# Attention over two heads in another order, and high and low values as one 256-column matmul

## The chip, the cores and the metric

The kernel runs on one core of a Trainium2 chip. The metric is device time in microseconds of one execution, as the median of several runs.

## What is computed

A transformer block over 2048 latent tokens of width 1024 with 256 context tokens: modulated RMS norm, multi-head latent attention, a residual, a second norm, and a mixture of 32 experts. The attention is what matters here. Queries, keys and values of each of 8 heads are unfolded from low-rank latents, the 2048 latent queries attend to all 2304 keys:

```python
s = (jnp.einsum('bqhd,bkhd->bhqk', qn, kn_) + jnp.einsum('bqhd,bkd->bhqk', qr, kr_)) * scale
return jnp.einsum('bhqk,bkhd->bqhd', softmax_f32(s, v_.dtype), v_)
```

All of it is float32. The kernel gets near that with pairs of float16 values: a number is kept as a high and a low half, and a product is taken as high x high, high x low and low x high.

## The kernel before

Five parts follow each other, each a block of per-engine programs: `project` (latents), `attend`, `route`, `experts`, `combine`. Only `project`'s end, `attend` and the buffers that both share are touched.

`attend` loops over 8 heads. A head has three kinds of fills, which TensorE makes in two banks in turn (`tb`, in the trace `attend_tp`): 4 chunks of 512 queries (`qT`), 5 chunks of keys (`kT`; four of 512, one of 256) and 5 chunks of values (`v`). For each chunk ScalarE copies the high half out of the bank (L880), VectorE then forms the low half (L956) and frees the bank. The head's weights come in float32 (`w_raw`, and `w_o_raw` for the output matrix), loaded by GpSimd (L846, L848), and are split by ScalarE (L884, L885) and VectorE (L963).

Then come 16 turns of 128 queries, in a loop over `i` with `par` 0 and 1. In a turn TensorE computes `scores(h, i, par)`: 5 matmuls for each of 5 chunks of keys (L1084 to L1088, 25 in all). VectorE takes each chunk's maximum (L981), then the maximum of these, negated and scaled (L985, L987). ScalarE takes exp in three pieces (L902), each of which frees a part of the score banks, and writes the high halves of the probabilities (L909). GpSimd subtracts the low halves (L859), and SyncE issues two DMA transposes (L813). Two turns later TensorE runs `output`: for each of 18 key tiles three matmuls of 128 columns (L98 to L100 of `three_pass`, 54 in all) into `o_ps`. VectorE scales the result by the inverse row sum (L1000), SyncE stores it (L820).

Each engine takes its instructions strictly in the order in which its program is written, and waits on semaphores. The waits that the prediction speaks of: `scores` waits for exp of the turn before (`s_free`); the first fill of a head for the split weights (`w_ready`); a fill for its bank (`b_free`); the products of a loop turn for all value fills of the head (`b_free` again); a maximum for its chunk of scores (`s_full`).

Around a change of head, TensorE's order is: query fills, key fills, scores(h, 0, 0), products of turn 14 of the head before, scores(h, 0, 1), products of turn 15, all five value fills, and then the loop with scores(h, 1, 0).

## Time and profile before

| | us |
|---|---|
| runs: median (lowest, highest), 3 runs | 2796.16 (2793.77, 2796.41) |
| profiled execution | 2789.14 |
| its span, first to last instruction | 2787.4 |
| TensorE busy in the span | 2478.0 (89%) |
| VectorE, ScalarE, GpSimd busy | 1590.0, 1467.1, 1117.5 |

Busy shares are averages over parts with different limits, so the stage is read by itself. In a row of the timeline the first number is the start in us from the span's start, the second the duration; then engine, line of the kernel, operation, output <- inputs, shapes and a count; in brackets, how long the engine had been idle and what ended that. A matmul's end is modelled, so two that follow each other at full rate overlap in the rows, and a wait of TensorE shows some tenths of a us short.

### The profile page before, as it was taken

What the parts mean: (1) busy time and instruction counts of PE and PEld (TensorE: products, weight loads), DVE (VectorE), ACT (ScalarE), POOL (GpSimd) and SP (SyncE); (2) the same over time, 40 slices, a digit from 0 to 9 for tenths busy, and PEclk for the clock granted to TensorE, in tenths of its full rate; (3) what the DMA queues carried; (4) which work ended last, traced back from release to release, by engine and by line L of the source; (5) the groups of instructions that cost most, each with busy time, mean ns of one, the idle gap of its engine ahead of it and who ended that gap; (6) DMA issues with size and microseconds to landing.
All of it is one profiled execution on the core that took longest, in us unless ns stands there. A gap on an engine that the chain in (4) does not pass through costs nothing. (4 is left out here: it accounts for less than half of the span.)

```text
span 2787.4 us, 60855 instructions
## 1 busy us (share of the span) xinstructions
PE 2478.0 (89%) x20997; PEld 1505.2 (54%) x20998; DVE 1590.0 (57%) x2751; ACT 1467.1 (53%) x2197; POOL 1117.5 (40%) x737
## 2 busy tenths in 40 slices
PE   6889869999999999999999969993899999999991
PEld 2455436666666666666666635552445555455451
DVE  3566635454544545454444435655787777876773
ACT  3566536565564656555655612332666555655653
POOL 0000025455454536454554500012475555555551
PEclk9999989999999999999999979995999999999996
DMA  7222128677685858676775863334999899997967
GB/s 255 91 91 91 45 65 157 115 153 143 123 160 109 157 110 159 120 149 116 138 148 107 161 195 134 121 115 161 342 325 342 261 291 305 319 322 227 318 199 267
DMA packets 767094, 502.17 MB, mean 180 GB/s; under 512 B 622482, under 2 KB 640570, under 8 KB 766992
## 3 DMA queue, kind: packets, MB, share of 16 engines
q1 hardware_dynamic: 742544, 458.17, 60.6%
q0 software_dynamic: 24496, 43.30, 6.9%
q8 instruction: 31, 0.51, 0.1%
q14 instruction: 23, 0.19, 0.0%
HBM read 303.82 MB, written 56.74 MB: 129 GB/s over the span
## 5 line engine op out<-in xcount | busy, mean ns | idle before, releaser
L859 POOL TENSOR_TENSOR attend_split<-attend_prob,attend_split 128x1024 f16<-128x1024 f32 (+1 forms) x256 | 601.6, 2371 | 572.7 <-ACT attend_split L909 572.7
L902 ACT ACTIVATE attend_prob<-attend_s_ps,attend_neg_max 128x1024 f32<-128x1024 f32 (+1 forms) x384 | 342.8, 896 | 418.4 <-DVE attend_neg_max L987 418.4
L981 DVE TENSOR_REDUCE attend_mx<-attend_s_ps 128x1 f32<-128x512 f32 (+1 forms) x640 | 395.1, 636 | 194.6 <-PE attend_s_ps L1088 179.8
L98 PE MATMUL attend_o_ps<-attend_v,attend_pT 128*128 128x128 f16 x2304 | 394.1, 220 | 7.7 <-DMA attend_pT<-attend_split 7.1
L100 PE MATMUL attend_o_ps<-attend_v,attend_pT 128*128 128x128 f16 x2304 | 394.2, 220 | 0.0
L99 PE MATMUL attend_o_ps<-attend_v,attend_pT 128*128 128x128 f16 x2304 | 394.1, 220 | 0.0
L909 ACT ACTIVATE attend_split<-attend_prob 128x1024 f16<-128x1024 f32 (+1 forms) x256 | 297.2, 1161 | 4.1
L2106 PE MATMUL experts_gu_ps<-gate_up_hi,experts_xThi 128*64 128x512 f16 x1280 | 256.3, 387 | 46.3 <-DVE gate_up_lo L1792 33.6
L2106 PE MATMUL experts_gu_ps<-gate_up_lo,experts_xThi 128*64 128x512 f16 x1280 | 255.2, 385 | 0.0
L2106 PE MATMUL experts_gu_ps<-gate_up_hi,experts_xTlo 128*64 128x512 f16 x1280 | 254.8, 384 | 0.0
L1940 POOL DMA_INDIRECT x<-experts_y_out,experts_target x80 | 194.8, 2435 | 139.5 <-DVE experts_y_out L2044 110.2
L1084 PE MATMUL attend_s_ps<-attend_kThi,attend_qThi 128*128 128x512 f16 (+1 forms) x640 | 229.5, 359 | 22.3 <-ACT attend_prob L902 13.5
L1792 DVE SCALAR_TENSOR_TENSOR gate_up_lo<-shared,gate_up_hi 128x2048 f16<-128x2048 f32 x96 | 218.5, 2288 | 40.4 <-ACT gate_up_hi L1786 40.3
L98 PEld LDWEIGHTS attend_o_ps<-attend_v,attend_pT 128*128 128x128 f16 x2304 | 225.6, 98 | 9.9 <-DMA attend_pT<-attend_split 4.6
L1087 PE MATMUL attend_s_ps<-krT_hi,qrT 128*128 128x512 f16 (+1 forms) x640 | 229.6, 359 | 0.0
L1086 PE MATMUL attend_s_ps<-attend_kThi,attend_qTlo 128*128 128x512 f16 (+1 forms) x640 | 229.6, 359 | 0.0
L1085 PE MATMUL attend_s_ps<-attend_kTlo,attend_qThi 128*128 128x512 f16 (+1 forms) x640 | 229.5, 359 | 0.0
L1088 PE MATMUL attend_s_ps<-krT_lo,qrT 128*128 128x512 f16 (+1 forms) x640 | 229.4, 358 | 0.0
L99 PEld LDWEIGHTS attend_o_ps<-attend_v,attend_pT 128*128 128x128 f16 x2304 | 225.6, 98 | 1.4
L100 PEld LDWEIGHTS attend_o_ps<-attend_v,attend_pT 128*128 128x128 f16 x2304 | 225.6, 98 | 0.0
L1000 DVE TENSOR_SCALAR attend_o_out<-attend_o_ps,attend_inv 128x128 f32<-128x128 f32 x128 | 44.9, 351 | 292.1 <-PE attend_o_ps L100 290.9
L1935 POOL DMA_INDIRECT experts_xe<-h,experts_source x83 | 153.5, 1849 | 104.7 <-issue 54.2
(285 smaller groups left out, 4941.2 us busy)
## 6 DMA issues: line engine op xcount, KB each, us to landing
shared<-in_w_up SPq DMA_DIRECT2D x64, 1024.0 KB, 7.8
down_raw<-in_w_down SPq DMA_DIRECT2D x64, 1024.0 KB, 9.4
shared<-in_w_gate SPq DMA_DIRECT2D x32, 1024.0 KB, 6.5
gate_raw<-in_w_gate SPq DMA_DIRECT2D x32, 1024.0 KB, 6.4
shared<-in_mod_w SPq DMA_DIRECT2D x8, 2048.0 KB, 8.1
project_x_t<-in_xc SPq DMA_DIRECT2D x9, 1024.0 KB, 8.5
attn<-attend_o_out SPq DMA_DIRECT2D x128, 64.0 KB, 1.6
gate_up_hi<-attn SPq DMA_DIRECT2D x16, 512.0 KB, 3.9
```

The lines of the kernel that those rows point to most:

```text
L98: pe.matmul(out, lhs[0], rhs[0], start=first, stop=False)
L99: pe.matmul(out, lhs[0], rhs[1], start=False, stop=False)
L100: return pe.matmul(out, lhs[1], rhs[0], start=False, stop=last)
L859: pool.tensor_tensor(split[part][par][:, 1, :], prob[:, cols[part][0]:cols[part][1]], split[part][par][:, 0, :], ALU.subtract).then_inc(lo ...
L902: act.activation(prob[:, k0:k1], row[:, k0:k1], ACT.Exp, bias=neg_max[:, 1:2], scale=SOFTMAX_SCALE, accum_out=rsum[:, n:n + 1]).then_inc(s ...
L909: act.activation(split[part][par][:, 0, :], prob[:, cols[part][0]:cols[part][1]], ACT.Copy).then_inc(hi_ready[part], 1)
L981: step.did(dve.tensor_reduce(mx[:, c:c + 1], s_ps[:, c, 0:SB[c][1]], AX.X, ALU.max))
L1084: pe.matmul(out, qT[0][:, q], kT[0][:, keys], start=True, stop=False)
L1085: pe.matmul(out, qT[0][:, q], kT[1][:, keys], start=False, stop=False)
L1086: pe.matmul(out, qT[1][:, q], kT[0][:, keys], start=False, stop=False)
L1087: pe.matmul(out, r, krT[0][:, keys], start=False, stop=False)
L2106: ins = pe.matmul(gu_ps[lanes[h], :], xT[rows][:, c, :], keep["gate_up"][low][:, par, k, :, h * HALF_FF:(h + 1) * HALF_FF], start=(c == 0 ...
```

## The change

1. `three_pass` in `output` becomes two matmuls per key tile: the high probabilities against high and low values side by side (256 columns, into 256 columns of `o_ps`), then the low probabilities against the high values (128 columns, added to the first half). VectorE's output becomes two instructions, the second of which adds the two halves and waits for the first.
2. The products of turns 14 and 15 of a head move: the first between the query and key fills of the next head, the second behind the key fills. SyncE's two stores move ahead of the next head's transposes with them.
3. The value fills are cut in two: chunks 0 and 1 follow scores(h, 0, 0), chunks 2 to 4 follow scores(h, 0, 1). ScalarE fills 0 to 2 after turn 0 and 3, 4 after turn 1.
4. The split of the next head's weights moves from behind the value fills into turns (1, 0) and (1, 1), and the split of `w_o` is apart from that of the others. GpSimd's load for the head after next moves behind two pairs of turns.
5. `w_raw` is allocated ahead of `project`, and head 0's three weight loads are issued by GpSimd inside `project`.

```diff
+        @block.gpsimd
+        def _(pool):
+            pool.wait_ge(w_ready, 3)
+            load_head(pool, io, keep["w_raw"], 0, keep["w_raw_in"])
...
+def load_head(pool, io, w_raw, h, loaded):
+    for dst, src, k in ((w_raw[:, 0:RC, :], io["w_uq"], RC), (w_raw[:, RC:RC + KC, :], io["w_uk"], KC),
+                        (w_raw[:, RC + KC:RC + 2 * KC, :], io["w_uv"], KC)):
+        src = src[ds(h, 1)] if not isinstance(h, int) else src[h:h + 1]
+        pool.dma_start(dst, src.rearrange("a (k p) n -> p (a k) n", p=P)).then_inc(loaded, 16)
...
             def head(h, first=False):
+                if not first:
+                    for par in range(2):
+                        store(h - 1, NT - 2 + par, par)
                 for par in range(2):
                     turn(h, 0, par)
-                    if not first:
-                        store(h - 1, NT - 2 + par, par)
...
             with pool.Fori(0, HEADS - 2) as h:
                 low_halves(h * HALF_NT)
+                low_halves(h * HALF_NT + 1)
                 wait_alone(pool, w_ready, 2 * h + 4, pool_passed)
                 load(h + 2)
-                with pool.Fori(1, HALF_NT) as i:
+                with pool.Fori(2, HALF_NT) as i:
...
             def head(h, first=False, last=False):
                 queries_keys(h)
-                for par in range(2):
-                    step(h, 0, par, first=first)
-                values(h)
+                if first:
+                    split_w_o(h)
+                step(h, 0, 0, first=first)
+                values(h, 0, 3)
+                step(h, 0, 1, first=first)
+                values(h, 3, NS)
                 if not last:
                     split_weights(h + 1)
-                with act.Fori(1, HALF_NT) as i:
+                step(h, 1, 0)
+                if not last:
+                    split_w_o(h + 1)
+                step(h, 1, 1)
+                with act.Fori(2, HALF_NT) as i:
...
-                dve.tensor_scalar(o_out[:, par, :], o_ps[:, 0:VD], inv[:, 2 * par + 1:2 * par + 2], None, ALU.mult).then_inc(o_ready, 1)
+                scale = inv[:, 2 * par + 1:2 * par + 2]
+                dve.tensor_scalar(o_out[:, par, :], o_ps[:, VD:2 * VD], scale, None, ALU.mult).then_inc(low_ready, 1)
+                dve.wait_ge(low_ready, st + 1)
+                dve.scalar_tensor_tensor(out=o_out[:, par, :], in0=o_ps[:, 0:VD], scalar=scale, in1=o_out[:, par, :],
+                                         op0=ALU.mult, op1=ALU.add).then_inc(o_ready, 1)
...
                 for c in range(QB):
                     wait_bank(n + c)
...
+                if not first:
+                    output(h, 0, 0)
                 for c, (k0, w) in enumerate(SB):
                     wait_bank(n + QB + c)
...
-                        ins = three_pass(pe, o_ps[:, 0:VD], [pT[part][par][:, a * n + j, :] for a in range(2)],
-                                         [v[:, key, a, :] for a in range(2)], key == 0, key == KT - 1)
+                        pe.matmul(o_ps[:, 0:2 * VD], pT[part][par][:, j, :], v[:, key, :, :].rearrange("p a n -> p (a n)"),
+                                  start=(key == 0), stop=False)
+                        ins = pe.matmul(o_ps[:, 0:VD], pT[part][par][:, n + j, :], v[:, key, 0, :], start=False, stop=(key == KT - 1))
...
             def head(h, first=False):
-                queries_keys(h)
-                for par in range(2):
-                    scores(h, 0, par)
-                    if not first:
-                        output(h, 0, par)
-                values(h)
+                queries_keys(h, first)
+                if not first:
+                    output(h, 0, 1)
+                scores(h, 0, 0)
+                values(h, 0, 2)
+                scores(h, 0, 1)
+                values(h, 2, NS)
```

Where the order changes, on VectorE at the value fills of the first head. In the rows, L956 (L986 in the change) is the pass over a filled bank, `attend_mx` a chunk's maximum, `attend_neg_max` the turn's, `attend_inv` the inverse row sum, `attend_w_hlo` and `shared` the split weights. Before:

```order
L981 TENSOR_REDUCE attend_mx<-attend_s_ps 128x1 [waits attend_s_full]
L991 TENSOR_REDUCE attend_inv<-attend_rsum 128x1 [waits attend_s_free]
L993 RECIPROCAL attend_inv<-attend_inv 128x1 [waits attend_max_step]
L981 TENSOR_REDUCE attend_mx<-attend_s_ps 128x1 [waits attend_s_full] x4
L985 TENSOR_REDUCE attend_neg_max<-attend_mx 128x1 [waits attend_max_step]
L987 TENSOR_SCALAR attend_neg_max<-attend_neg_max 128x1 [waits attend_max_step]
L956 SCALAR_TENSOR_TENSOR attend_v<-attend_tp,attend_v 128x4x128 [waits attend_b_copied] x4
L956 SCALAR_TENSOR_TENSOR attend_v<-attend_tp,attend_v 128x2x128 [waits attend_b_copied]
L963 SCALAR_TENSOR_TENSOR attend_w_hlo<-attend_w_raw,attend_w_hhi 128x1024 [waits attend_w_hi]
L963 SCALAR_TENSOR_TENSOR shared<-attend_w_o_raw,shared 128x1024
```

The same place in the change:

```order
L986 SCALAR_TENSOR_TENSOR attend_v<-attend_tp,attend_v 128x4x128 [waits attend_b_copied] x2
L1019 TENSOR_REDUCE attend_mx<-attend_s_ps 128x1 [waits attend_s_full]
L1029 TENSOR_REDUCE attend_inv<-attend_rsum 128x1 [waits attend_s_free]
L1031 RECIPROCAL attend_inv<-attend_inv 128x1 [waits attend_max_step]
L1019 TENSOR_REDUCE attend_mx<-attend_s_ps 128x1 [waits attend_s_full] x4
L1023 TENSOR_REDUCE attend_neg_max<-attend_mx 128x1 [waits attend_max_step]
L1025 TENSOR_SCALAR attend_neg_max<-attend_neg_max 128x1 [waits attend_max_step]
L986 SCALAR_TENSOR_TENSOR attend_v<-attend_tp,attend_v 128x4x128 [waits attend_b_copied] x2
L986 SCALAR_TENSOR_TENSOR attend_v<-attend_tp,attend_v 128x2x128 [waits attend_b_copied]
```

Two of the five value passes moved ahead of the maxima of turn 1, three stayed behind them, and the two weight splits left this place.

VectorE at the start of the last head, before (`attend_o_out` is the scaled output):

```order
L956 SCALAR_TENSOR_TENSOR attend_qTlo<-attend_tp,attend_qThi 128x512 [waits attend_b_copied] x4
L956 SCALAR_TENSOR_TENSOR attend_kTlo<-attend_tp,attend_kThi 128x512 [waits attend_b_copied] x4
L956 SCALAR_TENSOR_TENSOR attend_kTlo<-attend_tp,attend_kThi 128x256 [waits attend_b_copied]
L981 TENSOR_REDUCE attend_mx<-attend_s_ps 128x1 [waits attend_s_full]
L991 TENSOR_REDUCE attend_inv<-attend_rsum 128x1 [waits attend_s_free]
L993 RECIPROCAL attend_inv<-attend_inv 128x1 [waits attend_max_step]
L981 TENSOR_REDUCE attend_mx<-attend_s_ps 128x1 [waits attend_s_full] x4
L985 TENSOR_REDUCE attend_neg_max<-attend_mx 128x1 [waits attend_max_step]
L987 TENSOR_SCALAR attend_neg_max<-attend_neg_max 128x1 [waits attend_max_step]
L1000 TENSOR_SCALAR attend_o_out<-attend_o_ps,attend_inv 128x128 [waits attend_o_stored0,attend_inv_ready,attend_o_full]
```

And in the change:

```order
L986 SCALAR_TENSOR_TENSOR attend_qTlo<-attend_tp,attend_qThi 128x512 [waits attend_b_copied] x4
L1029 TENSOR_REDUCE attend_inv<-attend_rsum 128x1 [waits attend_s_free]
L1031 RECIPROCAL attend_inv<-attend_inv 128x1 [waits attend_max_step]
L1039 TENSOR_SCALAR attend_o_out<-attend_o_ps,attend_inv 128x128 [waits attend_o_stored0,attend_inv_ready,attend_o_full]
L1041 SCALAR_TENSOR_TENSOR attend_o_out<-attend_o_ps,attend_inv,attend_o_out 128x128 [waits attend_low_ready]
L986 SCALAR_TENSOR_TENSOR attend_kTlo<-attend_tp,attend_kThi 128x512 [waits attend_b_copied] x4
L986 SCALAR_TENSOR_TENSOR attend_kTlo<-attend_tp,attend_kThi 128x256 [waits attend_b_copied]
L1039 TENSOR_SCALAR attend_o_out<-attend_o_ps,attend_inv 128x128 [waits attend_o_stored1,attend_inv_ready,attend_o_full]
L1041 SCALAR_TENSOR_TENSOR attend_o_out<-attend_o_ps,attend_inv,attend_o_out 128x128 [waits attend_low_ready]
```

Both outputs of the head before moved ahead of the first maxima, one in front of the key passes and one behind them, and each is two rows now.

## Rows read from the trace of the kernel before

**Rows 1.** The page's first line: span and instructions

```profile
span 2787.4 us, 60855 instructions
```

**Rows 2.** Busy time by stretch: PE, PEld, DVE, ACT, POOL, clock, DMA share, GB/s

```profile
59.50:77.00 17.50, 17.50 (x103) 9.99 (x102) 10.58 (x19) 8.85 (x26) 0.00 (x0) 1.00 0.00 0
500.00:1616.00 1116.00, 1078.01 (x10515) 728.81 (x10511) 534.55 (x1265) 640.05 (x1038) 558.87 (x252) 1.00 0.70 135
```

**Rows 3.** Timeline of TensorE over a steady turn in head 3

```profile
907.23 0.38 PE L1084 MATMUL attend_s_ps<-attend_kThi,attend_qThi 128*128 128x512 f16 x1
...
911.55 0.27 PE L1084 MATMUL attend_s_ps<-attend_kThi,attend_qThi 128*128 128x256 f16 x1
...
912.09 0.22 PE L98 MATMUL attend_o_ps<-attend_v,attend_pT 128*128 128x128 f16 x1
...
915.11 0.38 PE L1084 MATMUL attend_s_ps<-attend_kThi,attend_qThi 128*128 128x512 f16 x1
```

**Rows 4.** Timeline: VectorE in the projection, then the start of attention

```profile
56.88 2.29 DVE L460 SCALAR_TENSOR_TENSOR project_w_qrlo<-qrT,project_w_qrhi 128x2048 f16<-128x2048 f32 x1 [1.11 <-ACT project_w_qrhi L294]
...
355.28 1.28 ACT L873 ACT_TABLE_LOAD   x1 [1.48 <-PEq L106]
362.10 1.06 ACT L884 ACTIVATE attend_w_hhi<-attend_w_raw 128x1024 f16<-128x1024 f32 x1 [5.54 <-DMA attend_w_o_raw<-in_w_o]
...
364.14 1.23 DVE L963 SCALAR_TENSOR_TENSOR attend_w_hlo<-attend_w_raw,attend_w_hhi 128x1024 f16<-128x1024 f32 x1 [9.43 <-ACT shared L885]
...
366.56 0.61 PE L98 MATMUL attend_tp<-cqT_hi,attend_w_hhi 128*128 128x512 f16 x1 [14.14 <-DVE shared L963]
```

**Rows 5.** Timeline of TensorE in head 0: its waits

```profile
386.37 0.38 PE L1084 MATMUL attend_s_ps<-attend_kThi,attend_qThi 128*128 128x512 f16 x1 [1.18 <-DVE attend_kTlo L956]
...
393.58 0.39 PE L1084 MATMUL attend_s_ps<-attend_kThi,attend_qThi 128*128 128x512 f16 x1 [2.19 <-ACT attend_prob L902]
...
407.50 0.29 PE L98 MATMUL attend_tp<-attend_w_hhi,ckvT_hi 128*128 128x128 f16 x1 [4.52 <-DVE attend_v L956]
...
422.12 0.39 PE L1084 MATMUL attend_s_ps<-attend_kThi,attend_qThi 128*128 128x512 f16 x1 [1.59 <-ACT attend_prob L902]
```

**Rows 6.** Timeline of TensorE from head 4 to head 5: its waits

```profile
1004.04 0.39 PE L1084 MATMUL attend_s_ps<-attend_kThi,attend_qThi 128*128 128x512 f16 x1 [1.08 <-DVE attend_kTlo L956]
...
1024.15 0.23 PE L98 MATMUL attend_tp<-attend_w_hhi,ckvT_hi 128*128 128x128 f16 x1 [1.50 <-DVE attend_v L956]
...
1037.41 0.39 PE L1084 MATMUL attend_s_ps<-attend_kThi,attend_qThi 128*128 128x512 f16 x1 [1.61 <-ACT attend_prob L902]
...
1157.86 0.39 PE L1084 MATMUL attend_s_ps<-attend_kThi,attend_qThi 128*128 128x512 f16 x1 [1.09 <-DVE attend_kTlo L956]
```

**Rows 7.** Timeline of VectorE: a steady turn's output and next maximum

```profile
907.59 0.35 DVE L1000 TENSOR_SCALAR attend_o_out<-attend_o_ps,attend_inv 128x128 f32<-128x128 f32 x1 [2.32 <-PE attend_o_ps L100]
908.51 0.69 DVE L981 TENSOR_REDUCE attend_mx<-attend_s_ps 128x1 f32<-128x512 f32 x1 [0.57 <-PE attend_s_ps L1088]
```

**Rows 8.** Timeline of ScalarE and VectorE at the start of head 4

```profile
1010.01 1.12 ACT L902 ACTIVATE attend_prob<-attend_s_ps,attend_neg_max 128x1024 f32<-128x1024 f32 x1 [6.63 <-DVE attend_neg_max L987]
...
1022.79 1.06 ACT L880 ACTIVATE attend_v<-attend_tp 128x512 f16<-128x512 f32 x2
...
1023.40 1.29 DVE L956 SCALAR_TENSOR_TENSOR attend_v<-attend_tp,attend_v 128x512 f16<-128x512 f32 x2 [2.89 <-ACT attend_v L880]
...
1027.67 1.13 DVE L956 SCALAR_TENSOR_TENSOR attend_v<-attend_tp,attend_v 128x512 f16<-128x512 f32 x2 [0.65 <-ACT attend_v L880]
...
1032.54 0.68 DVE L981 TENSOR_REDUCE attend_mx<-attend_s_ps 128x1 f32<-128x512 f32 x1
...
1036.05 1.11 ACT L902 ACTIVATE attend_prob<-attend_s_ps,attend_neg_max 128x1024 f32<-128x1024 f32 x1 [5.82 <-DVE attend_neg_max L987]
```

**Rows 9.** Busy time in the 2.5 us behind two gaps of TensorE

```profile
393.58:396.08 2.50, 2.50 (x7) 0.94 (x8) 0.41 (x1) 2.47 (x6) 0.24 (x1) 0.56 0.03 7
...
2086.88:2089.38 2.50, 2.50 (x12) 1.30 (x14) 2.50 (x2) 1.99 (x2) 1.52 (x2) 0.50 1.08 316
```

More of the change, by code:

```diff
@@ L841, in _, with load_o, load @@
         def _(pool):
[L842 to L846 removed]
+            def load_o(h):
                 rows = ds(h * P, P) if not isinstance(h, int) else slice(h * P, h * P + P)
                 pool.dma_start(w_o_raw[:, :], io["w_o"][rows, :]).then_inc(w_in, 16)
[L850 removed]
+            def load(h):
+                load_head(pool, io, w_raw, h, w_in)
+                load_o(h)
+            load_o(0)
             for part in range(2):
@@ L892, in queries_keys, with values @@
                     fill(n + QB + c, tb[(QB + c) % 2], kT[0][:, k0:k0 + w], w, 1 / WS)
-            def values(h):
-                for c, (k0, w) in enumerate(SB):
+            def values(h, c0, c1):
+                for c in range(c0, c1):
+                    w = SB[c][1]
                     fill(FILLS * h + QKF + c, tb[(QKF + c) % 2], v[:, c * KPB:c * KPB + w // P, 0, :], w, 1 / WS)
@@ L972, in queries_keys, with values @@
                     fill(n + QB + c, tb[(QB + c) % 2], kT[0][:, s], kT[1][:, s], w, 1 / WS)
-            def values(h):
-                for c, (k0, w) in enumerate(SB):
+            def values(h, c0, c1):
+                for c in range(c0, c1):
+                    w = SB[c][1]
                     s = slice(c * KPB, c * KPB + w // P)
@@ L1011, in step_of @@
                 row_max()
-                if out:
+                if between:
+                    between(h + 1)
+                if not (isinstance(i, int) and i == 0):
                     output(h * HALF_NT + i - 1, par)
             def head(h, first=False, last=False):
-                queries_keys(h)
-                step_of(h, 0, 0, old=not first, out=not first)
-                step_of(h, 0, 1, out=not first)
-                values(h)
-                if not last:
-                    split_weights(h + 1)
-                with dve.Fori(1, HALF_NT) as i:
-                    step.enter((i - 1) * (2 * STEP), 2 * STEP)
+                queries_keys(h, first)
+                if first:
+                    split_w_o(h)
+                else:
+                    output(h * HALF_NT - 1, 1)
+                step_of(h, 0, 0)
+                values(h, 0, 2)
+                step_of(h, 0, 1)
+                values(h, 2, NS)
+                step_of(h, 1, 0, None if last else split_weights)
+                step_of(h, 1, 1, None if last else split_w_o)
+                with dve.Fori(2, HALF_NT) as i:
+                    step.enter((i - 2) * (2 * STEP), 2 * STEP)
                     for par in range(2):
                         step_of(h, i, par)
-                step.leave(HALF_NT - 1)
+                step.leave(HALF_NT - 2)
             split_weights(0)
@@ L1062, in queries_keys, with values @@
                     ins.then_inc(b_full, 1)
-            def values(h):
+            def values(h, c0, c1):
                 n = FILLS * h + QKF
-                for c, (k0, w) in enumerate(SB):
+                for c in range(c0, c1):
+                    k0, w = SB[c]
                     wait_bank(n + c)
```

45 lines of the change are left out of this document (27 added, 18 removed).

## The prediction

> **What bounds the kernel now.** I read the page's span line first [rows 1], then busy time by stretch, then TensorE in order of time. The change touches only the attention stage (about 358 to 1616 us of a 2787.4 us span) and the last stretch of the projection before it. In that stage TensorE was busy for 1078 of 1116 us at a granted clock of 1.00 [rows 2]. The steady turn shows why nothing else matters there: scores start at 907.23, products with the values at 912.09, the next scores at 915.11, with no gap between matmuls [rows 3]. A turn is therefore 7.88 us of pure TensorE issue, and the stage loses time only where TensorE stands still: at its start [rows 4], inside head 0 [rows 5], and once between each two heads [rows 6]. So I cost the change on TensorE's queue, and use the other engines only to find when they release it.
>
> **The merged product.** Per 128 keys, three 128-column matmuls become one of 256 columns and one of 128. The columns stay 384; what goes is one matmul with its weight load, 18 x 128 = 2304 of them. From [rows 3], 20 score matmuls of 512 columns take 907.23 to 911.55, 0.216 us each, and 54 products of 128 columns take 912.09 to 915.11, 0.0559 each. A straight line through both has a slope of 0.417 ns per column and leaves 2.6 ns per matmul whatever its width. It puts a 256-column matmul at 0.109; the five score matmuls of 256 columns take 911.55 to 912.09, 0.108 each, so the line holds. Gain: 2304 x 2.6 ns = **6.0 us**. Bounds: nothing (if the 256-column form with accumulation is slower by that much) to 9 us (with 0.108). Weight loads don't come into it, since products already follow each other at 0.0559 with a new load for each.
>
> The Trainium skill (TensorE: Matmul & The Clock Gate, section "Back-to-back issue gap") gives about 81 ns per matmul for a sustained stream of weight load and matmul at 128 columns, and says that both set the spacing. The row contradicts it here: 55.9 ns in exactly such a stream. By the page a turn's products would last 54 x 81 ns = 4.4 us, where the row has 3.02, and dropping a load would be worth far more; I go by the row, and keep the page's case as a rival.
>
> **The second output instruction.** VectorE now takes the 256-column result in two steps, with a wait on its own first step. The old one lasted 0.35 and began 0.36 after the products ended at 907.23; the next maximum began at 908.51, after 0.57 of idle time [rows 7]. The new instruction is not in this trace. Below, it costs what the old one did, 0.35; above, 0.69, half of the 1.29 that two 512-wide scalar_tensor_tensor took [rows 8]. I take 0.35, being 128 wide, plus 0.04 for the handover: 907.59 + 0.74 = 908.33, before 908.51. With 0.69 it ends at 908.67, 0.16 late, which the wait for the next chunk swallows. In the loop it is therefore free. Its cover is VectorE's idle time; without it, it would be up to 0.4 x 128 = 50 us. Only the very last output has no cover: **0.4 us** lost. SyncE's store of each output starts as much later, with two turns to spare. The transposes that stand behind it in SyncE's queue wait for GpSimd anyway.
>
> **The start.** At present TensorE waits 14.14 us for head 0's weights: ScalarE loads its table at 355.28, waits for the last of four loads, copies at 362.10, VectorE begins at 364.14, TensorE at 366.56 [rows 4]. With three of the loads issued by GpSimd inside the projection, and the wait for w_o gone from this chain, what is left is the table load (355.28 + 1.28 = 356.56), one copy of 1.06 and one VectorE pass of 1.23 with two handovers of 0.04: TensorE starts at about 358.95. Gain: **7.6 us**. GpSimd's three issues hide in the projection: VectorE's pass over the third weight, which they wait for, ends at 56.88 + 2.29 = 59.2 [rows 4], and from 59.5 to 77 the DMA share was 0.00 [rows 2]. Without that cover they would cost a few us at most. TensorE's first matmul after the wait lasts 0.61, where 0.38 is usual in the loop [rows 3, 4]: it runs at 1.2 GHz. I expect the same after 6.5 us, so no gain there.
>
> **Between two heads, walked.** The products of the last two turns of a head now stand between the query and the key fills, and behind the key fills. Before, a head takes 1157.86 - 1004.04 = 153.82 us [rows 6]. Its matmuls need 16 x 7.88 + 72 x 0.216 + 6 x 0.109 + 108 x 0.0559 = 148.32. So TensorE stands for 5.50 us per head; the three waits shown are 1.08, 1.50 and 1.61, each 0.16 short since a matmul's recorded end is later than the next one's possible start, and two bank waits of 0.28 are below the limit of the view. Now the new order, on the clock of the end of scores(h, 0, 0):
>
> - Key fills: the query banks drain during the first product, the wait for the last key fill hides under the second. Left are two bank waits of 0.28: 0.56.
> - exp of turn 0 starts 1.10 later (1004.04 + 4.86 to 1010.01), and ScalarE is free for the first value fills 4.91 after that (1022.79 less 1010.01 + 7.88). VectorE follows after 0.61 and takes 1.29 for two [rows 8]: done at 7.9.
> - TensorE meanwhile does value chunks 0 and 1 (48 x 0.0559), scores(h, 0, 1) from 2.68 to 7.54, chunks 2 and 3 to 10.22. Chunk 4 needs chunk 2's bank, whose VectorE pass is queued behind the five maxima of turn 1. These start at 7.9, and exp follows 3.51 later (1032.54 to 1036.05): 11.4. Chunk 2's pass ends at 12.1. **Stall 1.93.**
> - Chunk 4 ends at 12.82, scores(h, 1, 0) at 17.68; its first chunk is free 1.36 after exp's start (1036.05 to 1037.41), at 12.78, just in time. ScalarE fills chunks 3 and 4 only after turn 1, at 16.3; VectorE needs 0.61 and 1.13 more: 18.07. The first product of the loop waits for all value fills. **Stall 0.45.** It ends at 21.1.
> - The maxima of turn 2 are queued behind those fills: 18.07 + 3.51 + 1.36 = 22.94. **Stall 1.86** for scores(h, 1, 1). The weight split, which made this wait in the old order, now hides in it.
>
> Sum 4.80 against 5.50: **0.70 us** per boundary, 4.2 over six. The seventh, into the last head, had no weight split and so no third wait (1.61 + 0.16): there 3.73 becomes 4.80, 1.1 lost. Net **3.1 us**. The edit thus removes the waits of the key fills and makes one in the value fills.
>
> **Head 0** has the same new order without the two early products. Before, from its first scores to scores(0, 1, 1): 386.37 to 422.12, 35.75 us, with waits of 2.19, 4.52 and 1.59 [rows 5]. By the walk it is 4.86 + 22.94 = 27.80. The split of w_o that moves ahead of the first maximum (about 1.2 us) catches up while chunks arrive every 1.08. Gain: **7.95 us**, 3.3 of it lost now to the lower clock after the 2.19 and the 4.52.
>
> **The sum.** 6.0 + 7.6 + 3.1 + 7.95 - 0.4 = 24.3 us. Against the profiled execution (2789.14 us, of which the span is 2787.4) that is 2764.8. The median of the runs shown is 2796.16, 7.0 above that execution, so I carry the difference over: **2771.9 us**.
>
> **Rivals.**
> 1. *The stalls pull the clock down.* Six of the eighteen gaps between 2.0 and 2.2 us in this trace were followed by a granted clock at the lower level: after 2.19 us at 393.58 it read 0.56, after 2.03 at 2086.88 it read 0.50 [rows 9]. After the waits of 1.5 and 1.6 us between heads it never fell: the stage reads 1.00 throughout [rows 2]. My stalls would show as 1.77 and 1.70, just under. If VectorE's passes are 0.4 us longer than I take, both fall at every boundary: the turn after 393.58 lost about 1.7 us, so 16 x (1.7 + 0.4) = 34 us more, **2806 us**, slower. Against it: a low clock during scores(h, 1, 0) is partly hidden, since VectorE is late there anyway. Chance 0.05.
> 2. *Only some of that*, one stall per head longer and at the lower clock: 8 x (1.7 + 0.5) = 18, **2790 us**, about no change. Chance 0.10.
> 3. *The merged matmul saves nothing*: **2778 us**. Chance 0.06.
> 4. *The waits between heads mostly vanish*, if ScalarE or VectorE releases earlier than the walk says: half of 8 x 4.8, **2753 us**. Chance 0.10.
> 5. *A weight load is worth far more than 2.6 ns*, so that the products shrink until exp binds: TensorE could start the next scores 1.10 + 1.36 = 2.46 after the last ones, 0.56 below the products' 3.02. That is at most 0.56 x 128 = 72 us for the merge instead of 6.0, **2706 us**. This is the page's case above, and the row speaks against it. Chance 0.02.
>
> **How the numbers follow.** The forecast (2764 to 2780) has 0.67. The range reaches down to rival 4 and up to rival 2: 2754 to 2789. A measurement of this kernel can tell some 0.2%, 5.6 us, from no change. Faster by more: the forecast, rivals 3, 4 and 5 and a little of 2, 0.87; within: 0.08; slower: 0.05.
>
> **What would show it.** A steady turn of 7.83 us with the merged pair at 0.164 to 0.165; TensorE's first matmul of the stage some 6.5 us after the last of the projection; per head three waits of about 1.8, 0.3 and 1.7 us, the first at value chunk 4, none at the first scores; a head of about 152.4 us. I am wrong if a second-step output delays the maxima in the loop, if the waits exceed 2 us and rows read a granted clock of 0.5 behind them, or if the first matmul comes later than 360 us.

## The result and the profile after

The median of 20 runs is **2787.89 us** against 2794.36 for the kernel before, measured beside it: a ratio of 0.9974, 95% interval 0.9967 to 0.9982, or 6.5 us less. Forecast were 2771.9 us and a gain of 24.3. The sign held, the size did not: a quarter of the gain came. The trace says the same on one execution: the span fell from 2787.4 [rows 1] to 2785.1 us, and the matmul that opens the next stage starts 4.94 us sooner, at 1616.68 instead of 1621.62.

The page's first line after, and the group of the 256-column matmuls with what ended the waits ahead of them (19.1 us of 22.8 are waits for the transposed probabilities):

```profile
span 2785.1 us, 56277 instructions
...
L1152 PE MATMUL attend_o_ps<-attend_v,attend_pT 128*128 128x256 f16 x2304 | 399.3, 275 | 22.8 <-DMA attend_pT<-attend_split 19.1 <-DVE attend_v L986 2.6 <-DVE attend_o_out L1041 1.0
```

What the prediction said of single places is there. The steady turn, TensorE's timeline (start, duration, engine and line, operation): first product, scores, next first product, next scores. It answers to [rows 3].

```profile
906.07 0.27 PE L1152 MATMUL attend_o_ps<-attend_v,attend_pT 128*128 128x256 f16 x1
906.17 0.22 PE L1154 MATMUL attend_o_ps<-attend_v,attend_pT 128*128 128x128 f16 x1
906.23 0.27 PE L1152 MATMUL attend_o_ps<-attend_v,attend_pT 128*128 128x256 f16 x1
...
909.03 0.38 PE L1136 MATMUL attend_s_ps<-attend_kThi,attend_qThi 128*128 128x512 f16 x1
...
913.90 0.27 PE L1152 MATMUL attend_o_ps<-attend_v,attend_pT 128*128 128x256 f16 x1
...
916.87 0.38 PE L1136 MATMUL attend_s_ps<-attend_kThi,attend_qThi 128*128 128x512 f16 x1
```

From 909.03 to 916.87 is a turn of 7.84 (forecast 7.83); 18 pairs take 2.97, so 0.165 each. VectorE's two output instructions beside the next maximum answer to [rows 7]:

```profile
909.42 0.35 DVE L1039 TENSOR_SCALAR attend_o_out<-attend_o_ps,attend_inv 128x128 f32<-128x128 f32 x1 [2.30 <-PE attend_o_ps L1154]
909.81 0.35 DVE L1041 SCALAR_TENSOR_TENSOR attend_o_out<-attend_o_ps,attend_inv,attend_o_out 128x128 f32<-128x128 f32 x1
910.32 0.69 DVE L1019 TENSOR_REDUCE attend_mx<-attend_s_ps 128x1 f32<-128x512 f32 x1 [0.15 <-PE attend_s_ps L1140]
```

The second one takes 0.35, and 0.15 us of idle time are left: free, as said. Now the start, head 0 and the change from head 4 to head 5, TensorE's waits in brackets. This answers to [rows 4 to 6].

```profile
358.70 0.61 PE L98 MATMUL attend_tp<-cqT_hi,attend_w_hhi 128*128 128x512 f16 x1 [6.52 <-DVE attend_w_hlo L991]
...
395.67 0.23 PE L98 MATMUL attend_tp<-attend_w_hhi,ckvT_hi 128*128 128x128 f16 x1 [1.53 <-DVE attend_v L986]
406.34 0.39 PE L1136 MATMUL attend_s_ps<-attend_kThi,attend_qThi 128*128 128x512 f16 x1 [1.35 <-ACT attend_prob L925]
430.82 0.28 PE L1152 MATMUL attend_o_ps<-attend_v,attend_pT 128*128 128x256 f16 x1 [2.47 <-DMA attend_pT<-attend_split]
...
1019.10 0.23 PE L98 MATMUL attend_tp<-attend_w_hhi,ckvT_hi 128*128 128x128 f16 x1 [1.60 <-DVE attend_v L986]
1029.78 0.39 PE L1136 MATMUL attend_s_ps<-attend_kThi,attend_qThi 128*128 128x512 f16 x1 [1.51 <-ACT attend_prob L925]
1054.63 0.28 PE L1152 MATMUL attend_o_ps<-attend_v,attend_pT 128*128 128x256 f16 x1 [2.83 <-DMA attend_pT<-attend_split]
1175.87 0.23 PE L98 MATMUL attend_tp<-attend_w_hhi,ckvT_hi 128*128 128x128 f16 x1 [1.60 <-DVE attend_v L986]
```

The wait for head 0's weights is 6.52 instead of 14.14; the waits between heads stand where the walk put them, with 1.60 and 1.51 us. But the rows at 430.82 and 1054.63 are new. In each of heads 0 to 5, and in no other, the products of turn 3, part 2, wait 2.22 to 2.98 us for their transposes: 15.2 us together. From value chunk 4 to value chunk 4, a head now lasts 154.48 to 156.92 us, and only the last pair, with nothing left to load, 152.00.

What stands there? The queues of SyncE and GpSimd at the wait of head 1 (586.98), and the share of the DMA engines from 570 to 600 us, 0.75 us a digit; under it GpSimd's queue with packets, MB and the time that its packets took as a share of 16 engines; then the last load with KB and us from issue to landing, the second transpose of turn 3 (issued at 576.91), and a second transpose of a steady turn (issued at 923.31):

```profile
574.38 6.98 SPq L827 DMA_TRANSPOSE attend_pT<-attend_split  x2
576.75 0.78 POOL L737 DMA_DIRECT2D w_raw<-in_w_uq  x1
...
578.93 0.55 POOL L859 DMA_DIRECT2D attend_w_o_raw<-in_w_o  x1
...
582.83 7.15 SPq L827 DMA_TRANSPOSE attend_pT<-attend_split  x2
```

```profile
DMA  9949933599867999997999999999529999999400
...
q0 software_dynamic: 320, 1.05, 15.1%
...
attend_w_o_raw<-in_w_o POOLq DMA_DIRECT2D x1, 512.0 KB, 8.0
...
attend_pT<-attend_split SPq DMA_TRANSPOSE x1, 10.0
...
attend_pT<-attend_split SPq DMA_TRANSPOSE x1, 4.9
```

In the digit row, 9 is 90% or more. The pairs of transposes are those of turn 3 and turn 4. The four loads are issued from 576.75 on, the first of them 0.16 us ahead of turn 3's second transpose, and the DMA engines are then busy nearly without a break until the wait is over. Two transposes take 6.98 and 7.15 us by SyncE's queue, where 5.6 is usual. And that second transpose, for which TensorE waits, lands 10.0 us after its issue, where 4.9 is usual: 576.91 + 10.0 is the end of the wait. In the kernel before, the same four were issued at the change from head 4 to head 5 like this (GpSimd's timeline, then the DMA share from 1025 to 1055):

```profile
1033.37 0.77 POOL L846 DMA_DIRECT2D attend_w_raw<-in_w_uq  x1 [7.36 <-DVE shared L963]
...
1035.54 0.55 POOL L848 DMA_DIRECT2D attend_w_o_raw<-in_w_o  x1
```

```profile
DMA  9999999500000788584000019999999703999999
...
attend_w_o_raw<-in_w_o POOLq DMA_DIRECT2D x1, 512.0 KB, 4.0
```

There the loads lie between two stretches of zeros: they are the whole traffic, w_o lands 4.0 us after its issue instead of 8.0, and no transpose is in flight. The new order waits one pair of turns longer before it loads, and that pair is where the transposes of the new head already run.

Behind five of the six waits the clock fell too. Busy time of PE, PEld, DVE, ACT and POOL, clock, DMA share and GB/s in the 4 us behind the second wait (2.23 us) and the third (2.22 us):

```profile
586.98:590.98 4.00, 4.00 (x25) 2.58 (x26) 0.70 (x2) 2.35 (x4) 3.11 (x2) 0.65 1.15 230
743.14:747.14 4.00, 4.00 (x31) 2.63 (x32) 1.62 (x5) 2.37 (x4) 3.09 (x2) 1.00 1.15 230
```

0.65 is a mix of the two levels, 1.2 and 2.4 GHz; 1.00 is 2.4 GHz throughout. The head with the third wait is the one of 154.48 us: it lost its wait alone. The others lost some 1.7 us more each, what the prediction's first rival had put on a fall [rows 9].

### The profile page after: what moved, and what is told of

Read it like the earlier page. It is cut to its first block and busy times, and to the rows that moved or that the text cites. A ratio compares the mean times of both kernels' runs of the same rounds, so it can differ in the third digit from the quotient of the medians.

```text
span 2785.1 us, 56277 instructions
## 1 busy us (share of the span) xinstructions
PE 2478.9 (89%) x18693; PEld 1474.6 (53%) x18694; DVE 1634.5 (59%) x2879; ACT 1466.0 (53%) x2197; POOL 1108.1 (40%) x737
## 5 line engine op out<-in xcount | busy, mean ns | idle before, releaser
L1152 PE MATMUL attend_o_ps<-attend_v,attend_pT 128*128 128x256 f16 x2304 | 399.3, 275 | 22.8 <-DMA attend_pT<-attend_split 19.1
L1154 PE MATMUL attend_o_ps<-attend_v,attend_pT 128*128 128x128 f16 x2304 | 391.9, 220 | 0.0
L1152 PEld LDWEIGHTS attend_o_ps<-attend_v,attend_pT 128*128 128x128 f16 x2304 | 226.7, 98 | 55.3 <-DMA attend_pT<-attend_split 18.1
L1154 PEld LDWEIGHTS attend_o_ps<-attend_v,attend_pT 128*128 128x128 f16 x2304 | 226.9, 98 | 2.1
L1840 ACT ACTIVATE gate_up_hi<-shared 128x2048 f16<-128x2048 f32 x96 | 181.1, 1902 | 18.3 <-DMA shared<-in_w_gate 16.7
L2064 ACT ACTIVATE experts_act_g<-experts_gu_ps 128x256 f32<-128x256 f32 x80 | 30.7, 384 | 224.0 <-PE experts_gu_ps L2160 224.0
```

What stands on the lines that cost most here:

```text
L1152: pe.matmul(o_ps[:, 0:2 * VD], pT[part][par][:, j, :], v[:, key, :, :].rearrange("p a n -> p (a n)"), start=(key == 0), stop=False)
L1154: ins = pe.matmul(o_ps[:, 0:VD], pT[part][par][:, n + j, :], v[:, key, 0, :], start=False, stop=(key == KT - 1))
```

## The experiments

Theory A: the moved 1 MB per head makes the transposes late. Rival B: GpSimd, held up for 2.75 us by issuing, is late with the low halves. (The rows above already speak against it: the transpose that was late had been issued by 576.91, so its low halves were there, and it was late in landing.) Rival C: the new order bunches the transposes, whatever is loaded. All times below are medians, with the ratio to the kernel before, run beside it, in brackets; that kernel's own medians were 2791.4 to 2794.5, so differences between experiments are good to some 3 us.

**1. The loads cut to one row each**

```diff
-                load(h + 2)
+                load_small(h + 2)
...
+            def load_small(h):
+                for dst, src in ((w_raw[0:1, 0:1, :], io["w_uq"]), (w_raw[0:1, RC:RC + 1, :], io["w_uk"]),
+                                 (w_raw[0:1, RC + KC:RC + KC + 1, :], io["w_uv"])):
...
```

> The changed kernel with GpSimd's four loads for head h+2 cut to one row each (0.5 or 4 KB instead of 128 or 512 KB); their place in GpSimd's queue and their number stay. The weights of heads 2 to 7 are left out by this. Theory A (the loads' bytes, 1 MB per head, now land in the middle of back-to-back transposes and delay pT): the wait of 2.2 to 3.0 us in the products of turn (2,1) goes in all six heads, the five heads that read 154.48 to 156.92 us read 152.0 as the last pair does (20.7 us together), head 0 loses its own wait of some 2.5, so about 2765 us in all, 23 below the changed kernel. Rival B (GpSimd is held up by issuing four transfers, 2.75 us in its queue, so the low halves come late): the issues stay, so the wait stays, about 2788. Rival C (the transposes are bunched behind the boundary by the new order itself, whatever is loaded): the wait stays, about 2788.

This kernel leaves out nearly all of the weights of heads 2 to 7, so what it computes differs from there on. 2803.62 us (1.0026), and yet theory A's: the attention stage lost all six waits. TensorE at the value chunks of heads 1 and 2:

```profile
550.81 0.23 PE L98 MATMUL attend_tp<-attend_w_hhi,ckvT_hi 128*128 128x128 f16 x1 [1.60 <-DVE attend_v L995]
561.48 0.39 PE L1145 MATMUL attend_s_ps<-attend_kThi,attend_qThi 128*128 128x512 f16 x1 [1.51 <-ACT attend_prob L934]
702.88 0.23 PE L98 MATMUL attend_tp<-attend_w_hhi,ckvT_hi 128*128 128x128 f16 x1 [1.60 <-DVE attend_v L995]
```

A head lasts 152.07 us. From the stage's first matmul to the end of its last scores it is 1210.97 us, against 1235.63 in the changed kernel: 24.66 less. The total isn't comparable, which the expectation had overlooked: the expert matmuls number 1344 per kind where they were 1280, presumably because other attention results send tokens to other experts. Rivals B and C fall, since the issues (still 1.98 us of GpSimd's queue) and the order stayed.

**2. The loads, whole, behind the last low half of a head**

```diff
-                low_halves(h * HALF_NT + 1)
+                with pool.Fori(1, HALF_NT) as i:
+                    low_halves(h * HALF_NT + i)
                 wait_alone(pool, w_ready, 2 * h + 4, pool_passed)
                 load(h + 2)
-                with pool.Fori(2, HALF_NT) as i:
-                    low_halves(h * HALF_NT + i)
```

> The changed kernel with all four loads for head h+2 moved behind the last low half of head h, whole and computing the same: they then land while TensorE makes the next head's queries, when only the last turn's two transposes are in flight and nobody waits for these before the key fills are done. Theory A (the place of the 1 MB against the transposes): as with the small loads, heads of 152.0 us, about 2765 us. Rival B (GpSimd's issuing): also about 2765, since GpSimd has nothing else to do there. Rival C (the order itself bunches the transposes): the wait in turn (2,1) stays, about 2788. If the loads delay the last turn's transposes by more than the query and key fills last, a new wait stands ahead of the second output product instead, and the gain is smaller by it.

**2763.03 us** (0.9889, 0.9875 to 0.9903), 2 us under what was expected and 24.9 under the changed kernel. It beats both kernels. TensorE at the same places, then the DMA share from 505 to 535 us, where the loads of head 2 now lie:

```profile
547.42 0.23 PE L98 MATMUL attend_tp<-attend_w_hhi,ckvT_hi 128*128 128x128 f16 x1 [1.60 <-DVE attend_v L985]
558.09 0.39 PE L1135 MATMUL attend_s_ps<-attend_kThi,attend_qThi 128*128 128x512 f16 x1 [1.50 <-ACT attend_prob L924]
699.49 0.23 PE L98 MATMUL attend_tp<-attend_w_hhi,ckvT_hi 128*128 128x128 f16 x1 [1.60 <-DVE attend_v L985]
```

```profile
DMA  9999990991599887999999499400000000000200
...
attend_w_o_raw<-in_w_o POOLq DMA_DIRECT2D x1, 512.0 KB, 8.1
```

The loads collide here as well, with the last turn's transposes (w_o lands after 8.1 us, the second transpose after 10.3), but TensorE has the query fills to do, and nobody waits. So it is not the contention that costs, but who waits behind it. Theory A stands.

**3. The old kernel with the late place**

```diff
                 low_halves(h * HALF_NT)
+                low_halves(h * HALF_NT + 1)
                 wait_alone(pool, w_ready, 2 * h + 4, pool_passed)
                 load(h + 2)
-                with pool.Fori(1, HALF_NT) as i:
+                with pool.Fori(2, HALF_NT) as i:
```

> The kernel before with one edit: its four loads for head h+2 stand behind the low halves of the second pair of turns, where the changed kernel has them, instead of the first. Theory A: the old order pays for that place too, a wait of 2 to 3 us for pT per head in heads 0 to 5, so 6 x 2.2 to 6 x 4.1 = 13 to 25 us more, 2807 to 2819. Rival C (the new order is what bunches the transposes): no such wait, 2794.

2813.88 us (1.0070, 1.0057 to 1.0083): 19.4 more, in the middle of theory A's range. The wait appears in the old order too, in heads 0 to 5 (the first two here):

```profile
448.06 0.23 PE L98 MATMUL attend_o_ps<-attend_v,attend_pT 128*128 128x128 f16 x1 [2.50 <-DMA attend_pT<-attend_split]
...
604.24 0.23 PE L98 MATMUL attend_o_ps<-attend_v,attend_pT 128*128 128x128 f16 x1 [2.18 <-DMA attend_pT<-attend_split]
```

**4. The old kernel with the loads at the head's end**

```diff
-                low_halves(h * HALF_NT)
+                with pool.Fori(0, HALF_NT) as i:
+                    low_halves(h * HALF_NT + i)
                 wait_alone(pool, w_ready, 2 * h + 4, pool_passed)
                 load(h + 2)
-                with pool.Fori(1, HALF_NT) as i:
-                    low_halves(h * HALF_NT + i)
```

> The kernel before with its four loads for head h+2 moved behind the last low half of head h, the place that brought the changed kernel to 2763.0. Theory A (in the old order the loads already landed in a stretch in which no transpose runs): no gain, 2794 within 3. Rival D (the loads cost the old kernel something too, as they cost the changed one): a gain of 10 us or more, under 2785; then that much of the 31 us between before and the changed kernel with this place is not the change's.

2791.86 us (0.9998, 0.9988 to 1.0007): nothing. The old place was free, so the whole gain of experiment 2 over the kernel before belongs to the rest of the change.

**5 and 6. Half of the bytes away; the bytes spread**

```diff
-                load(h + 2)
+                load_head(pool, io, w_raw, h + 2, w_in)
                 with pool.Fori(2, HALF_NT) as i:
                     low_halves(h * HALF_NT + i)
+                load_o(h + 2)
```

> The changed kernel with half of the bytes moved: the three head weights (512 KB) stay behind the second pair's low halves, w_o (512 KB) goes behind the last. If the cost goes with the bytes that collide, half of the 25 us between 2787.9 and 2763.0 is left: 2775. If there is a point from which it costs (a turn of 7.83 us needs the DMA engines for two transposes of some 2.8, which leaves 2.2 per turn, and 512 KB take about half of the 8 us in which the 1 MB landed), the wait for pT is under 1 us: 2763 to 2768.

2773.88 us (0.9920): 10.9 of the 24.9 are left, with waits of 0.78 to 1.46 us and no fall of the clock seen in the heads' lengths. That looked like bytes. In experiment 6 the last argument of `load_head` picks among its three loads.

```diff
-                load(h + 2)
-                with pool.Fori(2, HALF_NT) as i:
+                load_head(pool, io, w_raw, h + 2, w_in, (0,))
+                low_halves(h * HALF_NT + 2)
+                load_head(pool, io, w_raw, h + 2, w_in, (1, 2))
+                low_halves(h * HALF_NT + 3)
+                load_o(h + 2)
+                with pool.Fori(4, HALF_NT) as i:
```

> The changed kernel with the same 1 MB per head beside the transposes, but spread over three places: 256 KB behind the second pair's low halves, 256 KB behind the third's, 512 KB behind the fourth's. If the cost goes with the bytes beside transposes, wherever they lie: 2788 as with the change. If each place has about 2.2 us of the DMA engines to spare per turn, and what is over in one turn is made up in the next: 2763 to 2768.

2765.18 us (0.9897), and no wait for transposes in any loop: the same bytes beside the same transposes cost nothing once they are apart. So there is some room beside the transposes. But w_o's 512 KB were free here in one piece, where the head weights' 512 KB had cost 10.9 us. Place or kind?

**7 to 9. Place against kind**

```diff
-                load(h + 2)
+                load_o(h + 2)
                 with pool.Fori(2, HALF_NT) as i:
                     low_halves(h * HALF_NT + i)
+                load_head(pool, io, w_raw, h + 2, w_in)
```

> The changed kernel with w_o alone (512 KB, one transfer of 4 KB rows) behind the second pair's low halves and the three head weights (512 KB in rows of 512 bytes) behind the last: the reverse of the kernel with half of the bytes moved, which lost 11 us. If it is the bytes at that place that cost, it loses the same: 2774, waits for pT of 0.8 to 1.5 us per head. If it is the kind of the transfer (three transfers with small rows), w_o costs nothing there, as it cost nothing behind the fourth pair: 2763 to 2767.

2765.68 us (0.9897), no wait.

```diff
-                load(h + 2)
-                with pool.Fori(2, HALF_NT) as i:
+                low_halves(h * HALF_NT + 2)
+                low_halves(h * HALF_NT + 3)
+                load_head(pool, io, w_raw, h + 2, w_in)
+                with pool.Fori(4, HALF_NT) as i:
                     low_halves(h * HALF_NT + i)
+                load_o(h + 2)
```

> The changed kernel with the three head weights behind the fourth pair's low halves, in the steady part of the loop, and w_o behind the last. If it is the place (the second pair, right behind the boundary, where turns 2 and 3 send their transposes 7.4 us apart instead of 7.8): 2763 to 2767, no wait. If it is the kind of the transfer: 2774 again, with the wait in the products of the turn that follows.

2772.67 us (0.9922), waits of 0.73 to 1.28 in heads 1 to 5 and none in head 0.

```diff
+                low_halves(h * HALF_NT + 2)
+                low_halves(h * HALF_NT + 3)
                 load(h + 2)
-                with pool.Fori(2, HALF_NT) as i:
+                with pool.Fori(4, HALF_NT) as i:
```

> The changed kernel with all four loads, 1 MB, behind the fourth pair's low halves. If it is only the place that costs: 2763 to 2767. If a turn can take up some 512 KB beside its transposes and the rest makes TensorE wait (with w_o alone there, two transposes took 8.04 us instead of 5.6 and nobody waited, so some 2.4 us of delay are covered): a wait of 2 to 3 us per head as at the second pair, 2775 to 2788, the upper end if the clock falls behind it.

2786.04 us (0.9978, 0.9966 to 0.9989), waits of 1.75 to 2.74. So the place inside the loop is not what counts: behind the second pair and behind the fourth, the head weights alone cost 11 and 10 us, all four 25 and 23. The kind of the transfer counts beside its bytes. The time that the loads' packets took, as a share of 16 engines over 570 to 600 us, in experiment 5 (head weights) and in experiment 7 (w_o):

```profile
q0 software_dynamic: 176, 0.52, 10.2%
```

```profile
q0 software_dynamic: 144, 0.52, 6.6%
```

Of 30 us that is 3.06 for the head weights and 1.98 for w_o, for equal bytes and much the same number of packets (176 and 144). The packets' time itself grows where transfers collide: at the old place, all four loads took 10.8% of 30 us, here 15.1%.

How much of this TensorE feels is read from one transpose: the second of the pair of turns behind which the loads stand, issued 0.15 us behind the first load. The rows give its us from issue to landing in head 1, with the head weights (experiments 5 and 8), with w_o (7), and in experiment 6 with w_uq's 256 KB in one transfer and with the 256 KB of w_uk and w_uv in two:

```profile
attend_pT<-attend_split SPq DMA_TRANSPOSE x1, 8.6
...
attend_pT<-attend_split SPq DMA_TRANSPOSE x1, 9.1
...
attend_pT<-attend_split SPq DMA_TRANSPOSE x1, 7.4
...
attend_pT<-attend_split SPq DMA_TRANSPOSE x1, 5.7
...
attend_pT<-attend_split SPq DMA_TRANSPOSE x1, 6.9
```

TensorE's wait for it begins 7.8 us after the issue (586.98 - 2.23 - 576.91 in the changed kernel), in every head with a wait of the changed kernel and of experiments 5, 8 and 9. So the wait is the landing less 7.8: 10.0 gives 2.2, 8.6 gives 0.8, 9.1 gives 1.3, and 7.4 none, as measured. From the usual 4.9 there are 2.9 us of slack, and bytes that delay the transpose by less cost nothing. That is why the same 1 MB is free in pieces: in experiment 6 no landing took more than 7.6.

Why the head weights delay it more than w_o is open. They come in three transfers with rows of 512 bytes, w_o in one with rows of 4 KB. Experiment 6 points at the number of transfers: with rows of 512 bytes, 256 KB delayed the transpose to 5.7 to 5.8 us in one transfer and to 6.4 to 6.9 in two. A kernel with other rows and the same number of transfers was not tried.

The Trainium skill (DMA: Bandwidth & Descriptors, section "Issuing engines are not separate DMA queues") says that transfers started by ScalarE, SyncE or GpSimd run on the same 16 engines and interleave. The runs agree: SyncE's transposes were late by what GpSimd loaded.

**10 to 12. The price of the merge**

```diff
-                        pe.matmul(o_ps[:, 0:2 * VD], pT[part][par][:, j, :], v[:, key, :, :].rearrange("p a n -> p (a n)"),
-                                  start=(key == 0), stop=False)
-                        ins = pe.matmul(o_ps[:, 0:VD], pT[part][par][:, n + j, :], v[:, key, 0, :], start=False, stop=(key == KT - 1))
+                        ins = three_pass(pe, o_ps[:, 0:VD], [pT[part][par][:, a * n + j, :] for a in range(2)],
+                                         [v[:, key, a, :] for a in range(2)], key == 0, key == KT - 1)
```

With it goes VectorE's second output instruction. Taken out of the changed kernel (10), added to the kernel before in reverse (11), and taken out of the kernel of experiment 2 (12):

> The changed kernel without the merged product: three matmuls of 128 columns per 128 keys again, and one output instruction on VectorE; the new order and the early loads stay. If the merge is worth what the prediction took (0.047 us in each of 128 turns): 6.0 us more, 2793.9, turns of 7.88. If the waits for pT absorb part of it (a slower turn leaves the transposes more room, so the turn behind a load gains back): 3 to 5 more, about 2792. If the merge saves nothing: 2788.

> The kernel before with one part of the change: per 128 keys one matmul of 256 columns and one of 128, and VectorE's output in two instructions; the old order, the old loads. The prediction's term: 2304 x 2.6 ns = 6.0 us, so 2788.4 and a steady turn of 7.83 instead of 7.88. If the second output instruction delays the maxima, part of it is eaten, down to 2794; if the merge saves nothing, 2794.4.

> The changed kernel with the loads behind the last low half (2763.0 us, its runs within 2 us of each other), and without the merged product: three matmuls of 128 columns again, one output instruction. The clean price of the merge, with no wait for pT in the loops: by the prediction's term 6.0 us, so 2769.0. By the heads read so far (153.82 before against 153.20 with the merge alone, 0.62 for a head of 16 turns, some of it handed to the waits between heads) 8 x 0.62 = 5.0, and the last products of the stage, which ended 2.2 to 2.9 us sooner in the kernels with the merge: 2770 to 2771. If the merge saves nothing: 2763.

Number 10: 2792.47 us (0.9992), 4.6 above the changed kernel; its range of runs, 2784 to 2797, and waits of 1.84 to 2.89 us blur it. Number 11: 2790.23 us (0.9985, 0.9974 to 0.9997), 2.8 below before; a head lasts 153.20 instead of 153.82. Number 12: 2769.43 us (0.9925, 0.9911 to 0.9938), 6.4 above experiment 2, and its trace is the clean one. Value chunk 4 of heads 1 and 2:

```profile
548.63 0.23 PE L98 MATMUL attend_tp<-attend_w_hhi,ckvT_hi 128*128 128x128 f16 x1 [1.59 <-DVE attend_v L984]
...
701.37 0.23 PE L98 MATMUL attend_tp<-attend_w_hhi,ckvT_hi 128*128 128x128 f16 x1 [1.59 <-DVE attend_v L984]
```

152.74 us a head against 152.07 with the merge. From the stage's first matmul to the next stage's, 1240.35 against 1233.78: 6.6 us, of which 5.2 lie ahead of the end of the last scores and 1.3 behind it. The medians of numbers 10 and 11 gave less, 4.6 and 2.8; such differences are good to some 3 us.

The 1.3 us come with the last transpose and not with the matmuls. The DMA traffic around the last transpose of the stage, with the transfer of the profile's instruction queue and the us to the transpose's landing, before and in experiment 2:

```profile
q8 instruction: 1, 0.02, 0.8%
...
attend_pT<-attend_split SPq DMA_TRANSPOSE x1, 6.5
```

```profile
attend_pT<-attend_split SPq DMA_TRANSPOSE x1, 4.9
```

In all five kernels without the merge that one 16 KB transfer starts 13.8 us behind the last scores, beside the last transpose, and this lands 6.5 us after its issue. In the nine with the merge the instruction queue's next transfer comes 6 to 17 us later, and the transpose lands after 4.9. The two go together in every trace; the transfer was not moved by itself.

## Why the prediction was wrong, step by step

From the traces, in us gained over the kernel before. Where a term needs a kernel without the loads' cost, experiments 2 and 12 give it.

| Step of the prediction | Forecast | Measured |
|---|---|---|
| merged product | 6.0 | 1216.16 - 1210.95 = 5.2 (2 against 12), to the last scores |
| last output, which pays for its second instruction | -0.4 | 24.18 - 22.84 = 1.3 (2 against 12), with the last transpose sooner |
| start: wait for head 0's weights | 7.6 | 14.14 - 6.52 = 7.6 |
| head 0, first matmul to scores(0, 1, 1) | 7.95 | 55.56 - 47.64 = 7.9 |
| from there to the last scores, without merge | 3.1 | 1174.39 - 1168.54 = 5.85 (12) |
| behind the last scores, without merge | not in the sum | 25.11 - 24.18 = 0.9 (12) |
| loads for head h+2 moved | not in the sum | 1210.95 - 1235.63 = **-24.7** (the changed kernel against 2) |

The right column adds up to 4.1 us; the changed kernel's trace has the next stage's first matmul 4.9 us sooner.

**The failed step** is that the sum has no term for GpSimd's load of the head after next. The diff moved it behind one more pair of turns; the prediction costed the three loads of head 0 that went into the projection, and said of SyncE's queue only that its transposes "wait for GpSimd anyway". That was costing a move at nothing without naming the cover: an idle stretch of the DMA engines at the old place, to be read from the trace of before as shown above. It was gone at the new one, and the edit took back 24.7 us of about 29.

**The merge**: right, 5.2 for 6.0 in the loops, which is 2.3 ns for each of the 2304 matmuls and loads that went, where 2.6 were forecast. The Trainium skill (TensorE: Matmul & The Clock Gate, section "Back-to-back issue gap") has about 81 ns per matmul for a sustained stream of weight load and matmul at 128 columns. The runs do not agree: the stream of before ran at 55.9 ns, and the rival that the prediction built on such a worth of a load, up to 72 us, did not come.

**The second output instruction**: right, 0.35 us and free in the loop; on the last output of the stage it cost the 0.4 that was forecast (0.73 in experiment 2 from the first step's start to the second's end, 0.35 in experiment 12). The upper bound of 0.69 was called half of 1.29, which is 0.65; nothing hangs on it.

**Start and head 0**: right, the start to 0.3 us: the first matmul came at 358.70 for 358.95. Head 0's agreement is in part luck. In the prediction's own window, from the first scores to scores(0, 1, 1), it took 406.34 - 378.90 = 27.4 instead of the 27.8 that were walked, a gain of 8.3. But the fills ahead of it took 0.4 longer than before, with a granted clock of 0.50 in their first 4 us against 0.57, where the prediction expected no difference.

**Between the heads**: the mechanism was right, the size was off. The stalls stood where the walk had them, each some 0.2 us shorter (1.60 and 1.51 shown for 1.77 and 1.70), and six boundaries gave 153.82 - 152.74 = 1.08 each instead of 0.70. At the last one the forecast loss was there, but it was smaller: from scores(6, 1, 1) to the last scores 251.45 before and 252.07 in experiment 12, 0.6 instead of 1.1. Six times 1.08 less 0.6 comes to the 5.85 of the table.

**The end**: the forecast 0.4 was paid, and 1.6 came back because the last transpose landed sooner (14.2 instead of 15.8 us behind the last scores), which the prediction did not have.

**The rivals**: rival 2 named 2790, one stall per head longer and at the lower clock, and the time came out at that. But its stall was VectorE's at the boundary; the real one is a DMA wait two turns on. That the times agree is coincidence. The prediction's own sign of being wrong, waits above 2 us with a lower granted clock behind them, came too, at a place that it did not look at. No rival had a transfer in it.

**The base**: I carried 7.0 us from the profiled execution to the median. Over 20 runs the median was 2794.36, and the changed kernel's profiled execution (2786.7) lies 1.2 below its median. Such a distance is scatter and not a constant.

Given back behind the stage: the first matmul of the next stage is 4.9 us early, the span's end 2.3. The next stage's long wait for `attn` reads 14.10 in the changed kernel, 11.79 before, and 12.77 and 12.79 in experiments 2 and 12. What sets it stays open.

## What to carry to other kernels

When an edit moves a transfer, look up what the DMA engines carry at the new place and who waits for that, as carefully as one does for a compute instruction; a transfer that is hidden where it stands is hidden by a gap, and the gap doesn't move with it. A load that is needed a whole head later belongs where the pipeline is empty, or in pieces so small that what they delay still comes in time. Before summing the gains, list every instruction that the diff moves and write a cover or a price beside each.

## What was not expected of the hardware

- Equal bytes were not equal: 512 KB in three transfers with rows of 512 bytes took 3.06 us of the DMA engines, brought the transpose's landing to 7.75 to 9.3 us and cost 10 to 11 us per execution; 512 KB in one transfer with rows of 4 KB took 1.98, brought it to 7.2 to 7.7 and cost at most 2.7. Even four loads of one row each (experiment 1) brought it to 5.7 to 5.9, from 4.9.
- The clock fell after five of six waits of 2.22 to 2.98 us in the changed kernel, each worth some 1.7 us on top. The length of the wait alone does not decide it: in experiment 3 the clock stayed at 1.00 after waits of 2.50 and 2.73 and fell after 2.47 and 2.62, and in experiment 10 it fell after 2.13 and 2.15.
- That these falls make the runs scatter is not shown. The changed kernel's runs go from 2778.9 to 2793.6 and experiment 9's from 2778.0 to 2793.7, experiment 2's only from 2761.8 to 2763.8. But experiment 3, with such waits, has 2811.4 to 2815.7, and experiment 12, without any, 2766.4 to 2775.9.
- A 16 KB transfer of the instruction queue stood beside a last transpose that landed 1.6 us later, in all five kernels without the merge and in none of the nine with it.
